# Odd projection of a two-layer encoder: order of splits and modulation tiles, homes of twelve tiles, place of two pooled halves

### What does this kernel compute?

```python
for l in range(DEPTH):
    mod = c_act @ ada_w[l] + ada_b[l]                 # 1024 x 6144 weights a layer
    sh1, sc1, g1, sh2, sc2, g2 = jnp.split(mod[:, None, :], 6, axis=-1)
    h = _rmsnorm(x, norm_mix_g[l]) * (1.0 + sc1) + sh1
    ...
        z = h @ odd_w_in[o_i]                         # 1024 x 5120
        o_c = _dilated_attention(q_c, k_c, v_c, slopes)
        o_d = _multiscale_pool(z[..., n_c:], pool_w[o_i], pool_scale[o_i])
        mixed = jnp.concatenate([o_c, o_d], axis=-1) @ odd_w_out[o_i]
    x = x + g1 * mixed
    h = _rmsnorm(x, norm_ffn_g[l]) * (1.0 + sc2) + sh2
    x = x + g2 * _conv_ffn(h, ffn_w_up[l], ffn_conv_w[l], ffn_conv_b[l], ffn_w_down[l])
```

### What was edited?

In units 0 to 8 VectorE's split comes ahead of the unit's tiles; from unit 9 on the order is as before. Tiles 0 to 11 have four homes (two new ones in a free part of SBUF, with their own semaphores), tiles 12 to 23 the two old ones. SyncE issues the tile loads that are due ahead of a unit's weight load instead of behind it. GpSimd, which later writes the same part of SBUF, waits until 12 tiles are summed. At the end, ScalarE's and VectorE's copies of the pooled channels follow step 11 of the attention, and TensorE's first pooled half follows step 12.

```diff
@@ -224,6 +224,10 @@
         cs_low = at("cs_low", [P, 2, ROW], F32, arena + 66 * K)
         cs = [cs_low[:, 0, :], cs_low[:, 1, :], mod_acc[:, 3072:3072 + ROW], mod_acc[:, 3072 + ROW:3072 + 2 * ROW]]
 
+        late_raw = at("late_raw", [P, 2, 1024], F32, arena + 52 * K)
+        late_home = [ada_raw[:, 0, :], ada_raw[:, 1, :], late_raw[:, 0, :], late_raw[:, 1, :]]
+        late_slot = [j % 4 if j < 12 else j % 2 for j in range(24)]
+
         y_tok = at("y_tok", [P, TT, D], F32, arena + 52 * K)
 
         acc = ctx.enter_context(nc.psum_tensor("acc", [P, 2, 512], F32))
@@ -251,7 +255,7 @@
         s_hi, s_lo, w_used = sem("s_hi"), sem("s_lo"), sem("w_used")
         ada_landed = [sem(f"ada_landed{i}") for i in range(2)]
         rest_landed = [sem(f"rest_landed{i}") for i in range(2)]
-        late_landed = [sem(f"late_landed{i}") for i in range(2)]
+        late_landed = [sem(f"late_landed{i}") for i in range(4)]
         last_landed = [sem(f"last_landed{i}") for i in range(2)]
         ada_used, acc_zeroed, mod_summed, mod_ready = sem("ada_used"), sem("acc_zeroed"), sem("mod_summed"), sem("mod_ready")
         rows_turned, vecs_ready, x_turned, x_ready, cact_ready = (
@@ -388,21 +392,21 @@
             down(0, DN0)
             def late_tile(j):
 
-                k, q = j // 3, j % 3
-                sp.wait_ge(ada_used, ADA3 + j - 1)
-                sp.dma_start(ada_raw[:, j % 2, :], ada_w[1, k * P:(k + 1) * P, 2048 + q * 1024:3072 + q * 1024]).then_inc(
-                    late_landed[j % 2], 16)
+                k, q, slot = j // 3, j % 3, late_slot[j]
+                sp.wait_ge(ada_used, ADA3 + max([0] + [i + 1 for i in range(j) if late_slot[i] == slot]))
+                sp.dma_start(late_home[slot], ada_w[1, k * P:(k + 1) * P, 2048 + q * 1024:3072 + q * 1024]).then_inc(
+                    late_landed[slot], 16)
 
             used_after = [p for p, count in enumerate(LATE_TILES) for _ in range(count)]
             j = 0
             for p in range(N_OI + N_OO):
+                while j < 24 and (j < 4 or used_after[j - (4 if j < 12 else 2)] + 6 <= p):
+                    late_tile(j)
+                    j += 1
                 if p < N_OI:
                     load(0, OI + p, columns(odd_w_in[0])[:, :, ODD[p] * 256:(ODD[p] + 1) * 256])
                 else:
                     load(0, OO + p - N_OI, columns(odd_w_out[0])[:, :, (p - N_OI) * 256:(p - N_OI + 1) * 256])
-                while j < 24 and (j < 2 or used_after[j - 2] + 6 <= p):
-                    late_tile(j)
-                    j += 1
             for j in range(j, 24):
                 late_tile(j)
             up(1, UP1)
@@ -465,6 +469,7 @@
             head(1, ADA2)
             pool.wait_ge(z_evicted, N_EI + POOL_UNITS)
             pool.wait_ge(s_odd, 32)
+            pool.wait_ge(ada_used, ADA3 + 12)
             u = zo[:, 18:20, :].rearrange("p u (g t) -> p (u g) t", g=2)
             link(pool.memset(pu[:], 0.0))
             link(pool.tensor_copy(pu[:, :, 8:8 + T], u))
@@ -710,9 +715,10 @@
                         nc.scalar.activation(to[:, :, 64:128], frm[:, :, 0:64].bitcast(F32), ACT.Copy).then_inc(wrapped, 1)
 
             act.wait_ge(pool_taken, 4)
-            nc.scalar.activation(h_hi[:, 4:8, :], work[:, 4:8, :], ACT.Copy).then_inc(h_hi_ready, 1)
             for s in range(BESIDE_ENDS, STEPS + 4):
                 dilated(s)
+                if s == BESIDE_ENDS:
+                    nc.scalar.activation(h_hi[:, 4:8, :], work[:, 4:8, :], ACT.Copy).then_inc(h_hi_ready, 1)
                 if s == STEPS:
                     preload(ACT.Sqrt)
                 if s in (12, STEPS + 3):
@@ -989,15 +995,16 @@
                 k, q = (j // 3, j % 3) if j < 24 else (j - 24, 3)
                 dve.wait_ge(ada_used, ADA3 + j - (0 if j > 24 else 1))
                 if j < 24:
-                    dve.wait_ge(late_landed[j % 2], 16 * (j // 2 + 1))
+                    home = late_home[late_slot[j]]
+                    dve.wait_ge(late_landed[late_slot[j]], 16 * late_slot[:j + 1].count(late_slot[j]))
                 else:
+                    home = ada_raw[:, j % 2, :]
                     dve.wait_ge(last_landed[j % 2], 16 * (j // 2 - 11))
                 sums = mod_acc[:, q * 1024:(q + 1) * 1024]
                 if k == 0:
-                    ins = dve.tensor_scalar(sums, ada_raw[:, j % 2, :], cact[:, 0:1], None, ALU.mult)
+                    ins = dve.tensor_scalar(sums, home, cact[:, 0:1], None, ALU.mult)
                 else:
-                    ins = dve.scalar_tensor_tensor(out=sums, in0=ada_raw[:, j % 2, :], scalar=cact[:, k:k + 1], in1=sums,
-                                                   op0=ALU.mult, op1=ALU.add)
+                    ins = dve.scalar_tensor_tensor(out=sums, in0=home, scalar=cact[:, k:k + 1], in1=sums, op0=ALU.mult, op1=ALU.add)
                 ins.then_inc(ada_used, 1)
 
             def ffn(l, first_up, first_down, idx):
@@ -1086,13 +1093,17 @@
             for p in range(N_OI):
                 for s in BESIDE.get(p, ()):
                     dilated(s)
+                if p < FIRST_HEADS:
+                    split_lo(0, OI + p + SPLIT)
                 for _ in range(LATE_TILES[p]):
                     late_tile(j)
                     j += 1
-                split_lo(0, OI + p + SPLIT)
-            mixed_lo(MIX_AT[1] + 1, slice(4, 8))
+                if p >= FIRST_HEADS:
+                    split_lo(0, OI + p + SPLIT)
             for s in range(BESIDE_ENDS, STEPS + 3):
                 dilated(s)
+                if s == BESIDE_ENDS:
+                    mixed_lo(MIX_AT[1] + 1, slice(4, 8))
             keep_mods(3, 24, big[:, 1])
             mixed_lo(MIX_AT[1] + 2, slice(0, 2))
             take_mods(3, 1, 16, 24, big[:, 1])
@@ -1489,9 +1500,9 @@
             pooled = {2: MIX_AT[1] + 1, 3: MIX_AT[1] + 1}
             attended_at = {0: MIX_AT[1] + 2, 1: MIX_AT[1] + 3}
             dilated(11)
+            dilated(12)
             pe.wait_ge(z_evicted, N_EI + N_OI)
             half_of(0, (4, 5, 6, 7), pooled, True)
-            dilated(12)
             dilated(13)
             half_of(1, (4, 5, 6, 7), pooled, True)
             for s in range(14, STEPS + 2):
```

### What did one profiled run look like?

How to read it: one execution, slowest core, us unless ns; L and a number is a source line. 1 busy time by engine, 2 the same in 40 slices (tenths; PEclk the granted TensorE clock), 3 DMA queues, 4 the chain that set the end, 5 groups by cost and what they waited for, 6 DMA issues and landing times.

```text
span 896.0 us, 16790 instructions
## 1 busy us (share of the span) xinstructions
PE 796.3 (89%) x6581; PEld 753.6 (84%) x6581; DVE 594.7 (66%) x856; ACT 424.0 (47%) x665; POOL 66.2 (7%) x72
## 2 busy tenths in 40 slices
PE   3499998977889999999976667999899899999996
PEld 3399995666879999999976667999778899999995
DVE  3966777788668999754473334876535878887444
ACT  4344474314246666653343222544534666666332
POOL 0200117000200000000000000620000000000000
PEclk9799996596989999999988888999899999999998
DMA  9999894303438998655614455665505378865501
GB/s 363 340 275 322 276 305 153 106 24 124 141 95 246 290 286 264 204 212 199 223 51 162 163 170 178 230 225 203 171 1 141 107 218 245 244 217 189 195 39 48
DMA packets 160052, 171.24 MB, mean 191 GB/s; under 512 B 5178, under 2 KB 142339, under 8 KB 158979
## 3 DMA queue, kind: packets, MB, share of 16 engines
q1 hardware_dynamic: 153667, 147.50, 51.8%
q0 software_dynamic: 6336, 23.07, 7.2%
HBM read 169.50 MB, written 1.05 MB: 190 GB/s over the span
## 4 chain that ended last, share of the span: by engine, by line
PE 73%; DVE 15%; DMA 8%; issue 2%; ACT 1%; SPq 1%; DVEq 0%; POOLq 0%; ACTq 0%
PE acc L1119 46%; PE big L1119 13%; DMA ada_raw<-in_ada_w 7%; DVE w_lo L752 4%; DVE mod_acc L821 2%; DVE qk L306 2%; PE big L1278 2%; PE aux L1179 1%; PE acc L1283 1%; DVE mod_acc L999 1%; PE big L1393 1%; PE aux L1255 1%; DVE mod_acc L762 1%; DVE work L795 1%; DVE rstd L783 1%
## 5 line engine op out<-in xcount | busy, mean ns | idle before, releaser
L1119 PE MATMUL acc<-h_hi,w_hi 128*128 128x256 f32 x1248 | 358.6, 287 | 36.2 <-DVE w_lo L752 17.5
L1119 PE MATMUL acc<-h_lo,w_hi 128*128 128x256 f32 x1248 | 354.3, 284 | 0.0
L1119 PE MATMUL acc<-h_hi,w_lo 128*128 128x256 f32 x1248 | 354.1, 284 | 0.0
L752 DVE TENSOR_TENSOR w_lo<-w_raw,w_hi 128x1024 fp32r<-128x1024 f32 x220 | 266.3, 1235 | 106.4 <-ACT w_hi L498 106.3
L1119 PEld LDWEIGHTS acc<-h_hi,w_hi 128*128 128x128 f32 x1248 | 244.0, 195 | 39.5 <-issue 19.8
L498 ACT ACTIVATE w_hi<-w_raw 128x1024 fp32r<-128x1024 f32 x220 | 224.5, 1050 | 94.2 <-PE big L1119 62.4
L1119 PEld LDWEIGHTS acc<-h_lo,w_hi 128*128 128x128 f32 x1248 | 244.0, 195 | 0.3
L1119 PEld LDWEIGHTS acc<-h_hi,w_lo 128*128 128x128 f32 x1248 | 243.6, 195 | 0.0
L1119 PE MATMUL big<-hid_hi,w_hi 128*128 (+1 forms) x352 | 97.5, 277 | 0.0
L1119 PE MATMUL big<-hid_lo,w_hi 128*128 (+1 forms) x352 | 97.2, 276 | 0.0
L1119 PE MATMUL big<-hid_hi,w_lo 128*128 (+1 forms) x352 | 97.2, 276 | 0.0
(11 more groups left out here) (191 smaller groups left out, 887.5 us busy)
## 6 DMA issues: line engine op xcount, KB each, us to landing
w_raw<-in_ffn_w_up SPq DMA_DIRECT2D x88, 512.0 KB, 5.0
ada_raw<-in_ada_w POOLq DMA_DIRECT2D x44, 512.0 KB, 5.9
w_raw<-in_ffn_w_down SPq DMA_DIRECT2D x44, 512.0 KB, 4.0
w_raw<-in_odd_w_in SPq DMA_DIRECT2D x40, 512.0 KB, 4.6
ada_raw<-in_ada_w SPq DMA_DIRECT2D x36, 512.0 KB, 5.7
w_raw<-in_even_w_in SPq DMA_DIRECT2D x32, 512.0 KB, 6.3
ada_first<-in_ada_w SPq DMA_DIRECT2D x5, 1024.0 KB, 8.0
w_raw<-in_even_w_out SPq DMA_DIRECT2D x8, 512.0 KB, 5.7
```

Source lines behind the costliest of these rows:

```text
L752: dve.tensor_tensor(w_lo[:, n % SPLIT, part], w_raw[:, n % RAW, part], w_hi[:, n % SPLIT, part].bitcast(F32), ALU.subtract).then_inc(s_lo, 1)
L1119: ins = pe.matmul(dst, lhsT, rhs, start=start and n == 0, stop=stop and n == 2, skip_group_check=True)
```

### How fast was the old version?

| | before |
|---|---|
| median of 3 runs, us | 898.32 |
| profiled execution, us | 897.63 |
| its span, us | 896.0 |
| mean granted TensorE clock | 0.925 |
| PE busy | 796.3 us (89%) |
| DVE busy | 594.7 us (66%) |
| ACT busy | 424.0 us (47%) |
| chain that ended last | PE 73%, DVE 15%, DMA 8% |

### Faster or slower?

Run time went down by 4.4%.

The changed kernel takes 858.35 us (median of four runs, 856.18 to 866.02) against 897.75 us for the kernel before in the same comparison: ratio 0.9561, 95% interval 0.9486 to 0.9636. The profiled execution took 856.18 us with a span of 854.5 us. A median counts all runs of a kernel, a ratio only those within 1.5% of that kernel's fastest.

A forecast was written before the change was run, and what follows sets the result against it. The prediction took a ring of waits in the odd projection, not an engine, as the bound. A 41.3 us gain less 3 us for late tiles, pooled halves zero, took 898.3 to 860 us, range 852 to 873.

The forecast's parts named there:

- a ring of waits, not an engine: First units of the odd projection: tile load, tile sum, weight split, next load take about 10.9 us per unit; matmuls 5.65.
- two cuts: Odd projection: the split no longer stands behind a tile in flight; tiles are asked for two or three units before use.
- Seven units at 5.65 us and a scoring step: Odd projection with TensorE setting the pace: 40.6 us instead of 81.9, a gain of 41.3 us.
- Three us off for tiles that land late: Odd projection: 3 us taken off the gain for modulation tiles that arrive late.
- The rate it rested on: Odd projection transfers: 13.2 MB in 40.6 us needs 325 GB/s, against 161 before and 217 in the next stage.
- The strongest rival: Odd projection: queue cannot carry the doubled pace, units wait as before, pooled halves add 3 us: 901 us; no separate chance.
- The pooled halves, zero give or take 2 us: End of the projection: step 12 fills a 3.5 us wait, halves start about 3 us later; net zero, within 2 us.
- step 12 fills the wait: End of the projection: attention step 12 would fill the 3.5 us that the pooled halves wait for VectorE.
- the net 38.3: Whole kernel: forecast gain of 38.3 us, the 41.3 us less 3 us for late tiles.
- its price of a unit: Odd projection: 48 matmuls of a unit that does not wait take 5.65 us.

### Why was the prediction right, and where its terms were off?

The main cause of the 39.4 us between the medians: before, units 3 to 10 of the odd projection each waited for one turn of a ring of about 10.9 us (load of a modulation tile, its sum on VectorE, the split of the next weights behind it, and the next tile's load queued behind a weight load that waits for that split), while its matmuls need 5.4 to 5.7 us. The change opens the ring, and the projection, from its first matmul to its last, falls from 181.2 to 136.3 us in the profiles: 27.8 us of TensorE's gaps and 17.1 us of matmuls at the lower clock.

- **That a ring of waits, not an engine, bound the stretch.** Right, and shown by cutting it in one place at a time: with VectorE's order alone the kernel took 864.72 us, with SyncE's order alone 863.97, with the four homes alone 866.31, against 858.35 for all. The intervals of these times overlap; the profiles separate them: each cut alone brings the projection to 141 to 143 us, 38 to 40 of the 44.9 us. The gains do not add, because with one cut a turn of the ring, still 11 to 12.2 us long, serves two units instead of one, and two units of matmuls take 10.9 to 11.3 us; TensorE then waits 2.3 to 4.0 us for splits instead of 27.8. The 4.5 to 6.9 us that each lacks against the full change are these waits and 2.2 to 2.8 us of slower matmuls. With homes and SyncE's order together the ring is off the chain of waits, as with all three. The prediction named two cuts and did not say that one would nearly do.
- **Seven units at 5.65 us and a scoring step, 40.6 us instead of 81.9, a gain of 41.3.** The gain was slightly too small. From the end of unit 2 to the start of unit 10 the changed kernel takes about 39.3 us (476.2 to 515.5), 42.6 less; its units ran at 5.44 us. The other 2.3 us of the projection's 44.9 lie outside that stretch: before, the first 24 matmuls of unit 10 still took 4.62 us, where 24 at the full clock take 2.8.
- **Three us off for tiles that land late.** This term failed: no sum of the projection waited for a load in the changed kernel. The rate it rested on was well placed, 325 GB/s forecast and 314 measured, at a DMA share of 0.95; the loads then finish inside the two or three units that they have. The strongest rival, a queue that cannot carry the doubled pace, so did not come, but with that share there is little room left.
- **The pooled halves, zero give or take 2 us: step 12 of the attention fills the 3.5 us that the first half waits, and the halves start about 3 us later.** The price and the delay were right: the kernel before with this move alone measured a ratio of 1.0001 (0.9961 to 1.0041), and the first half began 9.4 us behind the projection's end instead of 6.1. That step 12 fills the wait was wrong: moved there, it waited 2.6 us for its own operand from VectorE, and the half still 1.9 us, together 4.5 us instead of 3.5. The clock stayed low (0.75 in the 10.5 us from the half's start, 0.71 in 10.2 us before).
- **The sum.** 860 forecast, 858.35 measured. That the two lie so close is in part luck. The gain in the projection was 6.6 us above the net 38.3: the 3 us for late tiles, 1.3 us in the seven units and the 2.3 us outside them. The stretch from the projection's end to the sums of the modulation gave back 0.9 us, and 2.5 us lie ahead of the projection and behind those sums, where profiles scatter by more than that (the projection begins at 455.6 to 464.75 us in eight profiles). That leaves 41.5 us between the profiled spans; the medians differ by 39.4.

How the clock went with the gaps can be read from the timeline of the kernel before (start us, us, engine line op), behind a gap of 4.75 us that ended at 480.39 us:

```profile
480.99 0.41 PE L1119 MATMUL acc<-h_hi,w_lo 128*128 128x256 f32 x1
...
481.20 0.41 PE L1119 MATMUL acc<-h_hi,w_hi 128*128 128x256 f32 x1
...
486.23 0.28 PE L1119 MATMUL acc<-h_lo,w_hi 128*128 128x256 f32 x1
...
486.35 0.28 PE L1119 MATMUL acc<-h_hi,w_lo 128*128 128x256 f32 x1
```

At first the matmuls start 0.21 us apart, the lower of TensorE's two levels (1.2 GHz), and in the last two lines 0.12 us apart (2.4 GHz). The six whole units behind a gap, without attention steps between their matmuls, were busy 5.9 to 8.4 us each, 12.7 us more than six units at 5.44 us. Most of the clock's 17.1 us so lies behind the gaps, and it came back with them; the prediction had it inside its price of a unit, which was taken from a stretch at a granted clock of 0.98.

The Trainium skill, Perfetto Trace Analysis, section Optimization Strategy, says to find the gaps on the engine that is being optimized, find what its semaphore waits for, and make that start sooner or finish faster; it adds that consistent bubbles can mean too little SBUF or PSUM for the next tile. The trace agrees with the first (eight gaps, 27.8 us, all ended by a split). On the second the runs show more than one way: four homes alone left 4.0 us of these waits, and the two reorderings, with no new buffer, 2.8 and 2.3 us.

The Trainium skill, DMA: Bandwidth & Descriptors, section Rules for kernel authors, says to issue a DMA early and wait for it late. The trace agrees: the loads of tiles 12 and 13, issued 10 us ahead of the sum, cost no wait; with four homes alone tile 12 was issued 6.4 us ahead and cost VectorE 7.4 us.

### What carries over to other kernels?

When the chain of waits repeats the same few pieces once per unit and no engine is full, write them down as a ring and price the unit without it; cutting the cheapest link (here the order of two statements, with no memory) gave about nine tenths of what all cuts gave (39.7 of the projection's 44.9 us). A cut need not take the ring away: it is enough that one turn serves two units. Look at the hand-over where a deeper buffer goes back to a shallow one: the ring can close again there for one turn. And check what rate the faster pace asks of the transfers before counting the whole gain.

### What was not expected of the hardware?

In stretches without a gap and at a granted clock of 1.00, the same 48 matmuls of a unit took 5.44 us in some runs and 5.65 us in others (mean of a matmul 276 and 281 ns), units 1 to 7 of one profile all alike. In the run with VectorE's order alone and in the run with only that order put back the pace was 5.65; in the full change, and in the first units with SyncE's order alone or the homes alone, it was 5.44. What sets it was not tried.

The 16 DMA engines moved 314 GB/s over 40 us in loads of 512 KB at a share of 0.95, and neither TensorE nor the sums waited for one.
